# Expert-row gathers begun inside the query product, one step list per engine, and the two tables' rows issued in turn

## The edit

1. `ROUTE_DUE` is laid out by hand. Inside the `w_q` product now lie the routing of heads 0 and 1 of the first tile (before: head 0), the turning of `h` into token order, the issue of the first 16 rows of `u` (GpSimd) and the dots of the first 12 (VectorE).
2. `U_GROUPS` and `LEAD` set how many groups `u` runs ahead of `v`: 4 at first, 3 from group 16, 2 from group 32, 1 from group 48 (before: 1 everywhere). Groups 16, 32 and 48 issue no row of `u`.
3. `ROUTE_GROUP` is replaced by a list for each engine: `PE_GROUP`, `ACT_GROUP` and `ACT_LATE` (before and behind the coefficients and diagonals of the group), `DVE_GROUP`. The steps that finish the first tile are spread over groups 33 to 50.
4. Within a group GpSimd issues one row of `u`, one of `v`, and so on in turn.

```diff
+EARLY_ROWS = 12
+LEAD = [4 if n < 16 else 3 if n < 32 else 2 if n < 48 else 1 for n in range(64)]
+U_GROUPS = [[k for k in range(n + (LEAD[n - 1] if n else 4), min(64, n + 1 + LEAD[n]))] for n in range(64)]
...
+    for j, i in enumerate((38, 50, 60, 76)):
+        put(i, "route", 0, 0, j)
+    for j, i in enumerate((100, 105, 113, 136)):
+        put(i, "route", 0, 1, j)
+    for j, i in enumerate((44, 54, 64, 73, 150, 170, 190, 210)):
+        put(i, "tokens", 0, 0, j)
+    for k in range(4):
+        put(88 + 2 * k, "fetch", 0, 0, k)
+    for k in range(EARLY_ROWS):
+        put(130 + 10 * k, "dot", 0, 0, k)
+        put(133 + 10 * k, "fetch", 0, 0, k + 4)
...
+def plan_groups():
+    pe, act, act_late, dve = ([[] for _ in range(64)] for _ in range(4))
+    for r, (t, h) in enumerate((t, h) for t in range(2) for h in range(8) if t or h > 1):
+        pe[2 * r].append(("route", t, h, 0))
+        act_late[2 * r].append(("route", t, h, 0))
+        dve[2 * r + 1].append(("route", t, h, 1))
+        dve[2 * r + 2] += [("route", t, h, 2), ("route", t, h, 3)]
+        act[2 * r + 2].append(("route", t, h, 3))
+    for j in range(4):
+        n = 33 + j // 2
+        pe[n].append(("tile", 0, 0, j))
+        dve[n + 1].append(("tile", 0, 0, j))
+        act_late[n + 1].append(("tile", 0, 0, j))
+        dve[40 + j // 2].append(("tile", 0, 0, 5 + j))
+        act_late[40 + j // 2].append(("tile", 0, 0, 5 + j))
+        dve[43 + j].append(("low", 0, 0, j))
+        dve[47 + j].append(("tile", 0, 0, 9 + j))
...
 # ScalarE
-        coefficients(0)
+        for n in range(EARLY_ROWS // GRP):
+            coefficients(n)
         for n in range(NGROUP):
             t, g = group_of(n)
-            for step in ROUTE_GROUP[n]:
+            for step in ACT_GROUP[n]:
                 peer_step(*step)
-            if n + 1 < NGROUP:
-                coefficients(n + 1)
             if n == 0:
                 diagonals(0)
-            if n + 1 < NGROUP:
+            ahead = n + 1 < NGROUP and (n == 0 or U_GROUPS[n] != [n + 1])
+            if ahead:
                 diagonals(n + 1)
+            for k in [3] * (n == 0) + U_GROUPS[n]:
+                coefficients(k)
+            if n + 1 < NGROUP and not ahead:
+                diagonals(n + 1)
+            for step in ACT_LATE[n]:
+                peer_step(*step)
...
 # VectorE
-        u_dots(0)
+        for n in range(EARLY_ROWS // GRP):
+            coefficients(n)
         for n in range(NGROUP):
-            for step in ROUTE_GROUP[n]:
+            for step in DVE_GROUP[n]:
                 peer_step(*step)
-            if n + 1 < NGROUP:
-                u_dots(n + 1)
+            for k in [3] * (n == 0) + U_GROUPS[n]:
+                for i in range(GRP):
+                    u_dot(k, i)
+                coefficients(k)
...
 # GpSimd
+        def fetch_tick(n, s):
+            if (n, s) in ROUTE_DUE and ROUTE_DUE[n, s][0] == "fetch":
+                row = ROUTE_DUE[n, s][3]
+                u_gather(row // GRP, row % GRP)
+
+        ticks(FIRST["w_q"], 16, fetch_tick)
+        for n in range(NGROUP):
             for i in range(GRP):
...
-        ticks(FIRST["w_q"], 16)
-        u_gathers(0)
-        for n in range(NGROUP):
-            if n + 1 < NGROUP:
-                u_gathers(n + 1)
-            v_gathers(n)
+                for k in U_GROUPS[n]:
+                    u_gather(k, i)
+                v_gather(n, i)
```

More of the change, by code:

```diff
@@ L189 @@
 BRANCH_DUE, BRANCH_REST = plan_branches()
+EARLY_ROWS = 12
+LEAD = [4 if n < 16 else 3 if n < 32 else 2 if n < 48 else 1 for n in range(64)]
+U_GROUPS = [[k for k in range(n + (LEAD[n - 1] if n else 4), min(64, n + 1 + LEAD[n]))] for n in range(64)]
 def plan_routing():
-    steps = [("route", 0, 0, j) for j in range(4)] + [("tokens", 0, 0, j) for j in range(8)]
-    steps += [("route", t, h, j) for t in range(2) for h in range(8) for j in range(4) if (t, h) != (0, 0)]
-    due, groups = {}, []
@@ L197, in plan_routing @@
[L197 to L208, removed]
@@ L209, in plan_routing, with put @@
-    assert not steps
-    return due, groups
-ROUTE_DUE, ROUTE_GROUP = plan_routing()
+    due = {}
+    def put(i, *step):
+        while (FIRST["w_q"] + i // 16, i % 16) in due:
+            i += 1
+        due[FIRST["w_q"] + i // 16, i % 16] = step
+    for j, i in enumerate((38, 50, 60, 76)):
[4 more added lines that the diff above has]
+        put(i, "tokens", 0, 0, j)
@@ new lines, in plan_routing @@
+    for k in range(4):
[3 more added lines that the diff above has]
+        put(133 + 10 * k, "fetch", 0, 0, k + 4)
+    return due
+ROUTE_DUE = plan_routing()
+def plan_groups():
[15 more added lines that the diff above has]
+        dve[47 + j].append(("tile", 0, 0, 9 + j))
+    pe[37].append(("tile", 0, 0, 4))
+    act_late[37].append(("tile", 0, 0, 4))
+    dve[38].append(("tile", 0, 0, 4))
+    act_late[38].append(("tile", 0, 0, 13))
+    return pe, act, act_late, dve
@@ L216, in plan_cores @@
+PE_GROUP, ACT_GROUP, ACT_LATE, DVE_GROUP = plan_groups()
 def plan_cores(events, n_steps):
@@ L995, in peer_step @@
                 tokens(j)
-            else:
+            elif kind == "tile":
                 finish_tile(t, j)
@@ L1006, in tensor_program @@
             t, g = group_of(n)
-            for step in ROUTE_GROUP[n]:
+            for step in PE_GROUP[n]:
                 peer_step(*step)
@@ L1015, in tensor_program @@
                         te.wait_ge(htok_copied, 8)
+                        te.wait_ge(acc_free_act, FREED[PAIR["w_q"] + 7])
                 te.wait_ge(v_rows[i], 16 * (n + 1))
@@ L1532, in finish_tile @@
                               bias=Pm("eps_rms")).then_inc(tile_root, 1)
+            elif j == 13:
                 se.wait_ge(tile_r2, t + 1)
@@ L1564, in diagonals @@
                 se.wait_ge(v_summed, 4 * (n - 1))
-            else:
-                se.wait_ge(gemm_done, DONE_AT[FIRST["a_in"] - 1])
             for i in range(GRP):
@@ L1597, in scalar_program @@
         se.dma_start(small_w, a_small).then_inc(small_loaded, 16)
-        for j in range(13):
+        for j in (0, 1, 2, 3, 4, 13, 5, 6, 7, 8):
             finish_tile(1, j)
@@ L2193, in finish_tile @@
                 last.then_inc(tile_scaled, 1)
-                if t == 0:
-                    tile_low(t, g)
             else:
@@ L2211, in peer_step @@
                 finish_tile(t, j)
+            elif kind == "low":
+                tile_low(t, j)
+            elif kind == "dot":
+                u_dot(j // GRP, j % GRP)
         def route_tick(n, s):
@@ L2215, in route_tick, with u_dot, coefficients @@
                 peer_step(*ROUTE_DUE[n, s])
-        def u_dots(n):
+        def u_dot(n, i):
             t, g = group_of(n)
[L2219 to L2226, removed]
+            k = g * GRP + i
+            if k == 0:
+                ve.wait_ge(htok_copied, 4 * t + 4)
+            ve.wait_ge(u_rows[i], 16 * (n + 1))
+            ve.tensor_tensor_reduce(out=u_buf[i], in0=u_buf[i], in1=h_tok[:, t, :], scale=1.0, scalar=0.0,
+                                    op0=ALU.mult, op1=ALU.add,
+                                    accum_out=dots[t][:, k:k + 1]).then_inc(u_dotted, 1)
+        def coefficients(n):
+            t, g = group_of(n)
             ks = slice(g * GRP, (g + 1) * GRP)
@@ L2540, in gpsimd_program, with u_gather @@
         rms(1)
-        def u_gathers(n):
+        def u_gather(n, i):
             t, g = group_of(n)
-            ge.wait_ge(expert_done, 8 * t + g // 4 + 1)
-            for i in range(GRP):
[L2547 to L2562, removed]
@@ L2564, in gpsimd_program @@
-        ticks(FIRST["w_q"], 16)
-        u_gathers(0)
-        for n in range(NGROUP):
-            if n + 1 < NGROUP:
-                u_gathers(n + 1)
-            v_gathers(n)
+            k = g * GRP + i
+            if i == 0:
+                ge.wait_ge(expert_done, 8 * t + g // 4 + 1)
+            if n:
+                ge.wait_ge(u_dotted, 4 * (n - 1) + i + 1)
+            ge.indirect_dma_start(out=u_buf[i], out_offset=None, in_=u_tab, in_offset=bass.IndirectOffsetOnAxis(
+                ap=expert[t][:, k:k + 1], axis=0)).then_inc(u_rows[i], 16)
@@ new lines, in v_gather @@
+        def v_gather(n, i):
+            t, g = group_of(n)
+            k = g * GRP + i
+            if n == 0 and i == 0:
+                ge.wait_ge(gemm_done, DONE_AT[FIRST["a_in"] - 1])
+            if n:
+                ge.wait_ge(v_summed, 4 * (n - 1) + i + 1)
+            ge.indirect_dma_start(out=v_buf[i], out_offset=None, in_=v_tab, in_offset=bass.IndirectOffsetOnAxis(
+                ap=expert[t][:, k:k + 1], axis=0)).then_inc(v_rows[i], 16)
+        def fetch_tick(n, s):
+            if (n, s) in ROUTE_DUE and ROUTE_DUE[n, s][0] == "fetch":
+                row = ROUTE_DUE[n, s][3]
+                u_gather(row // GRP, row % GRP)
```

## The program it belongs to

```python
def peer(h, w_q, sub_keys, u_tab, v_tab):          # 8 heads, 16 experts each, tables of 16384 x 2048
    def block(xb):                                 # 128 tokens
        q = (xb @ w_q).reshape(128, 8, 2, 128)
        s = jnp.einsum('thcd,hcnd->thcn', q, sub_keys)
        s_top, i_top = lax.top_k(s, 16)
        cand = s_top[:, :, 0, :, None] + s_top[:, :, 1, None, :]
        cand_idx = i_top[:, :, 0, :, None] * 128 + i_top[:, :, 1, None, :]
        best, pos = lax.top_k(cand.reshape(128, 8, 256), 16)
        expert = jnp.take_along_axis(cand_idx.reshape(128, 8, 256), pos, axis=-1)
        gates = jax.nn.softmax(best, axis=-1)
        u_sel = u_tab[expert]
        v_sel = v_tab[expert]
        act = jax.nn.gelu(jnp.einsum('td,thkd->thk', xb, u_sel))
        return jnp.einsum('thk,thkd->td', gates * act, v_sel)
    ...

h = rmsnorm(x, norm_ffn)
x = rmsnorm(x + peer(h, peer_w_q, peer_sub_keys, peer_u, peer_v), norm_final)
x = second_block(x, ...)
```

## The kernel as it stood

| what | value |
|---|---|
| time, median of 3 runs | 3463.24 us (3462.65 to 3466.22) |
| the profiled execution's own time, and its span | 3464.93 us, 3463.6 us |
| TensorE busy / VectorE / ScalarE / GpSimd | 88% / 56% / 31% / 36% of the span |
| gathers (`software_dynamic` queue) | 73728 packets, 536.90 MB |
| weights (`hardware_dynamic` queue q1) | 40320 packets, 287.33 MB |
| chain that ended last | TensorE 63%, DMA 22% (rows of `v_tab`), VectorE 5%, ScalarE 4%, GpSimd 3% |
| first gather issued, on GpSimd | 812.94 us |

### One profiled run, no edit

The page is one execution under the profiler, slowest core; times in us unless marked ns, Lnnn a source line. Parts: engine busy times, 40 slices in busy tenths (PEclk is TensorE's granted clock), DMA queues, the critical chain, the costliest instruction groups (busy, mean ns, idle before and its releaser), DMA issues.

```text
span 3463.6 us, 41681 instructions
## 1 busy us (share of the span) xinstructions
PE 3060.5 (88%) x16774; PEld 2353.4 (68%) x16774; DVE 1954.7 (56%) x3223; ACT 1067.4 (31%) x1969; POOL 1263.4 (36%) x1169
## 2 busy tenths in 40 slices
PE   7999999987787787777787888899988999999999
PEld 6788889986333333333333334888888989999998
DVE  1798746455677767645444444655555545454453
ACT  1001234442111111120000002444445544556553
POOL 0543232223555555545555553222222322221121
PEclk9999999998999989998888898999999999999999
DMA  4344444447999999989999996322222334444444
GB/s 164 129 155 142 144 183 179 163 147 267 408 422 421 421 420 419 417 349 422 421 422 422 421 421 269 110 98 98 98 98 98 110 107 174 159 160 166 162 147 146
DMA packets 118848, 837.90 MB, mean 242 GB/s; under 512 B 12928, under 2 KB 14976, under 8 KB 17920
## 3 DMA queue, kind: packets, MB, share of 16 engines
q0 software_dynamic: 73728, 536.90, 37.6%
q1 hardware_dynamic: 40320, 287.33, 23.1%
q10 hardware_dynamic: 4608, 10.99, 0.9%
HBM read 833.08 MB, written 2.10 MB: 241 GB/s over the span
## 4 chain that ended last, share of the span: by engine, by line
PE 63%; DMA 22%; DVE 5%; ACT 4%; POOL 3%; issue 2%; ACTq 0%; DVEq 0%; POOLq 0%
PE ps L718 63%; DMA float_at<-v_tab,float_at 22%; DVE float_at L1849 2%; POOL float_at L2550 1%; ACT float32r_at L1312 1%; DVE float32r_at L1825 1%; POOL float_at L2561 1%; POOL float32r_at L2494 1%; DMA float_at<-x 0%; DVE float_at L2224 0%; POOL float_at L2582 0%; DVE float_at L2289 0%; ACT float_at L1650 0%; ACT L1687 0%; PE ps L734 0%
## 5 line engine op out<-in xcount | busy, mean ns | idle before, releaser
L718 PE MATMUL ps<-float_at 128*128 128x512 f32 (+6 forms) x6612 | 1817.1, 442 | 350.7 <-DMA float_at<-v_tab,float_at 252.2
L718 PEld LDWEIGHTS ps<-float_at 128*128 128x128 f32 (+2 forms) x6612 | 1109.7, 197 | 1020.4 <-issue 628.0
L718 PE MATMUL ps<-float32r_at 128*128 128x256 f32 (+1 forms) x9952 | 1322.5, 292 | 12.5 <-POOL float32r_at L2494 5.2
L718 PEld LDWEIGHTS ps<-float32r_at 128*128 128x128 f32 x9952 | 1248.9, 193 | 43.6 <-issue 23.7
L1825 DVE TENSOR_TENSOR float32r_at<-float_at,float32r_at 128x512 fp32r<-128x512 f32 x629 | 539.5, 888 | 564.4 <-ACT float32r_at L1312 564.0
L2224 DVE CUSTOM_DVE_ANT_0 float_at<-float_at 128x2048 f32<-128x2048 f32 x256 | 583.7, 2292 | 393.3 <-DMA float_at<-u_tab,float_at 387.1
L2481 POOL TENSOR_TENSOR float32r_at<-float_at,float32r_at 128x512 fp32r<-128x512 f32 x223 | 298.6, 1341 | 1129.2 <-ACT float32r_at L1312 1129.2
L1312 ACT ACTIVATE float32r_at<-float_at 128x512 fp32r<-128x512 f32 x852 | 480.5, 620 | 248.8 <-PE ps L718 248.8
L2561 POOL DMA_INDIRECT float_at<-v_tab,float_at x256 | 377.3, 1474 | 482.9 <-PE ps L718 462.2
L2550 POOL DMA_INDIRECT float_at<-u_tab,float_at x256 | 334.2, 1306 | 113.2 <-issue 76.4
L1849 DVE SCALAR_TENSOR_TENSOR float_at<-float_at 128x256 f32<-128x256 f32 (+4 forms) x574 | 282.8, 556 | 35.5 <-ACT float_at L1690 22.6
(11 more groups left out here) (224 smaller groups left out, 1199.9 us busy)
## 6 DMA issues: line engine op xcount, KB each, us to landing
float_at<-weights SPq DMA_DIRECT2D x272, 1024.0 KB, 4.8
float_at<-u_tab,float_at POOLq DMA_INDIRECT x256, 12.7
float_at<-v_tab,float_at POOLq DMA_INDIRECT x256, 12.5
float_at<-x ACTq DMA_DIRECT2D x2, 1024.0 KB, 16.9
float_at<-bcT ACTq DMA_DIRECT2D x8, 256.0 KB, 4.4
float_at<-x ACTq DMA_DIRECT2D x1, 2048.0 KB, 10.5
float_at<-rel_rev ACTq DMA_DIRECT2D x1, 2048.0 KB, 10.2
out<-float_at SPq DMA_DIRECT2D x8, 256.0 KB, 2.6
```

What stands on the lines that cost most here:

```text
L718: return te.matmul(out_, lhsT, rhs, start=start, stop=stop, skip_group_check=True)
```

## A guess before measuring

The prediction took the gather stage as bound by DMA and summed 20 + 8 + 10 - 5 = 33 us saved, later stages unchanged. It forecast 3430 us, between 3412 and 3452, with a 0.86 chance of faster.

## Measured

Run time went down by 1.0%.

The changed kernel took 3429.23 us (median of 4 runs, 3426.81 to 3429.78) against 3463.97 us before (4 runs): a ratio of 0.9898, 95% interval 0.9885 to 0.9912, so 34.7 us or 1.0% faster. The profiled execution took 3429.78 us, with a span of 3428.4 us.

A forecast was written before the change was run, and what follows sets the result against it.

The forecast's parts named there:

- DMA is the limit, 2.49 us a row: Gather stage, 813 to about 2133 us: bound by DMA at 422 GB/s, so a 1.05 MB row takes 2.49 us.
- Eight more rows moved by the end of the `w_q` product: By 834 us, perhaps 14 rows of `u` moved instead of some 6; eight rows are worth 20 us.
- The dip in DMA rate at the start: Between 825 and 875 us, 350 and 318 GB/s, worth 10 us; dots and coefficients made ready should win 8 us.
- a longer `w_q` product: In the `w_q` product, 12 dots and a second head on VectorE may stall weight splits, DMA nearly full: 5 us lost.
- Change of tiles: 1472 to 1558 us, 349 GB/s, costs 15 us; `u` two groups ahead and spread tile steps should win 10 us.
- The tail keeps nearly its length: End of the gather stage: TensorE's 30.5 us on the last 8 rows was to stay nearly as long.
- The way to slower: 14 heads left: `u` rows awaiting dots hold back `v`, 5 us empty DMA each, 70 us, 3500 us; chance slower 0.07.

## Afterwards

### Why the prediction was right, and where it was wrong

Main cause: the gather stage is bound by DMA at 421 to 422 GB/s, and the change lets it end 35.6 us earlier. About half of that is because 16 rows of `u` are issued inside the `w_q` product, where the DMA had room: with only those rows put back behind the product, the kernel took 3446.3 us, a loss of 17.1 us of the 34.7 us. The second part is the issue in turn: with only the old order put back (four rows of `u`, then four of `v`), it took 3441.2 us, a loss of 12.0 us. With both put back the gain was gone: 3466.6 us against 3462.2 us for the kernel before.

Forecast: 3430 us, 3412 to 3452. Measured: 3429.2 us. The prediction took the DMA as the limit and added up the empty DMA time that goes away. Its terms one by one:

- **DMA is the limit, 2.49 us a row: right.** With the issue in turn added alone to the kernel before, TensorE's busy time from 1600 to 2000 us fell from 323 to 297 us at the same 422 GB/s, so the faster TensorE brought no byte earlier in that stretch.
- **Eight more rows moved by the end of the `w_q` product, 20 us: right.** 13.68 MB against 6.20 MB by 834 us, 7.1 rows, 17.8 us; putting those rows back behind the product cost 17.1 us.
- **The dip in DMA rate at the start, 8 us won, and a longer `w_q` product, 5 us lost: right as a sum (3 us; 3.7 us measured up to 900 us), by other parts than said.** The product ends at 834.7 us against 830.2 us: VectorE is busy for 25.00 of 25 us from 800 to 825 us, a block of weights took up to 10.4 us to land, and 1.7 of the 4.5 us lie before the product's first step. From 850 to 875 us the dip is gone (414 against 318 GB/s), but from 825 to 850 us it is deeper (309 against 350). GpSimd issues in order, and a row of `u` that waits for the 13th dot (one row reduced on VectorE) stands in front of the first row of `v`; that one goes out at 842.75 us, 8 us behind the end of the product and 9 us later than before (833.72 us).
- **Change of tiles, 10 us: about the right size, credited in part to the wrong step.** From 1475 to 1600 us the DMA moved 372 GB/s before and 413 after, 14.8 and 2.7 us of empty time. I credited `u`'s lead of two groups and the spread steps. With the lead at one the DMA was full there (422 GB/s) and the kernel no slower (3422.7 us), so the lead of two was not what did it. The spread steps did their part: with them bunched again in the changed kernel the empty time was 9.5 us (390 GB/s) and the kernel took 3432.9 us, 3.7 us more. The part I did not name is the issue in turn, which added alone to the kernel before took the empty time to 6.8 us (399 GB/s). What I did not see either is that a group without rows of `u`, at each place where the lead falls by one, leaves the DMA short: 405 GB/s from 1100 to 1200 us against 422 before, 4 us. There GpSimd issues only rows of `v`, and waits 2.5 to 3.4 us for TensorE before each. So 7.9 us of net gain are left between 900 and 2060 us.
- **"The tail keeps nearly its length": this step failed.** The tail, TensorE's work behind its last wait for a row, fell from 30.5 to 17.4 us; less the time that the bytes still to come need, the gain is 6.3 us. With four rows of `u` and four of `v` issued at a time, rows of `v` arrive in bunches, and TensorE has eight of them in front of it when its last wait ends; in turn, five. At 3.5 us a row instead of 3.8 us that is the difference. With the issue in turn added alone to the kernel before, the last product ended 5.8 us earlier, and all of that was here: what this order lost up to 900 us (2.39 MB) it won back by 2060 us (2.36 MB).
- **The way to slower, rows of `v` held back behind `u` rows that wait for dots: it did not come about in the routing groups looked at.** From 900 to 1100 us, with the routing in, the DMA moved 421 GB/s before and after. It did come about once, at the first row of `v`.

The sum was 33 us and the result 34.7 us because an overlooked gain (the tail, 6 us) and an overlooked loss (the groups without `u`) stood on either side; that it came so close is in part luck. What stays open is why the two large parts, taken out together, cost 37.4 us and one at a time 17.1 and 12.0 us, and how much of the 12.0 us is TensorE's lower clock and how much the order of the transfers: no run changed the one without the other.

### What to carry to other kernels

Where a stage runs at the DMA's full rate, count bytes by time: what has moved when the stage opens, where the rate dips, and how much work the engine behind has in front of it when the last bytes land; busy time saved on another engine bought nothing here where the DMA was full (422 GB/s with TensorE busy for 323 or for 297 of 400 us). Look for a stage ahead with DMA to spare (here 160 GB/s of 422) and for buffers that are free by then, and move loads there. A head start that has to be given up again cost DMA time here where one of two streams paused (4 us at one such place), so look at those places. And try issuing two streams in turn rather than in bunches: that was worth 5.9 us alone and 12.0 us within this change.

### What was not expected of the hardware

TensorE's granted clock in the gathers went with the order of issue: from 1600 to 2000 us it was 0.87 to 0.89 in the three kernels that issue four rows at a time, and 1.00 in the five that issue in turn. TensorE between 1624 and 1664 us in the kernel before (start, length, what, idle before and its releaser):

```profile
1624.36 16.87 PE L718 MATMUL ps<-float_at 128*128 128x512 f32 x32 [3.31 <-DMA float_at<-v_tab,float_at]
1644.27 15.46 PE L718 MATMUL ps<-float_at 128*128 128x512 f32 x32 [3.03 <-DMA float_at<-v_tab,float_at]
1664.15 15.70 PE L718 MATMUL ps<-float_at 128*128 128x512 f32 x32 [4.42 <-DMA float_at<-v_tab,float_at]
```

And in the changed kernel:

```profile
1621.15 3.70 PE L757 MATMUL ps<-float_at 128*128 128x512 f32 x8 [1.27 <-DMA float_at<-v_tab,float_at]
1626.13 3.70 PE L757 MATMUL ps<-float_at 128*128 128x512 f32 x8 [1.27 <-DMA float_at<-v_tab,float_at]
1631.10 3.70 PE L757 MATMUL ps<-float_at 128*128 128x512 f32 x8 [1.27 <-DMA float_at<-v_tab,float_at]
```

Four rows at a time with idle times of 3.0 to 4.4 us between them ran at a mean granted clock of 0.87 from 1600 to 1800 us, a mixture of the 2.4 and the 1.2 GHz level; one row at a time with idle times of 1.27 us ran at 1.00, the 2.4 GHz level throughout, though TensorE was idle for more of the stretch (50 of 200 us against 38). The Trainium skill, "TensorE: Matmul & The Clock Gate", section "HAM oscillation — how this bites in real kernels", says that waits for DMA between bursts of products can drop the clock each time; the trace agrees, with 0.87 against 1.00. Where the DMA was full, the clock was worth nothing: 422 GB/s at 0.87, and 422 GB/s at 1.00 in the kernel before with only the issue in turn added. It can have counted in the tail and in the groups without `u`, where rows wait for TensorE.

The rate of the gathers, 421 to 422 GB/s in most stretches and 418 GB/s in the mean from 900 to 2060 us in the changed kernel, holds for rows of 8 KB per partition, picked from the tables by index. The Trainium skill, "DMA: Bandwidth & Descriptors", section "Where 436 GB/s comes from", gives 435 GB/s as the ceiling of the ports; the trace's 421 to 422 GB/s stay 3% under it. The same section of the Trainium skill also says that a limit of about 358 GB/s on the HBM's side binds transfers between HBM and SBUF; the trace does not agree, and the measurement decides: one core alone read its tables at 421 to 422 GB/s.
